# The first stage's u projection in seven products, its squares moved to the out-projection, and a bank order for the out-projection

**Trace summary.** The page is one execution under the profiler, slowest core; times in us unless marked ns, Lnnn a source line. Parts: engine busy times, 40 slices in busy tenths (PEclk is TensorE's granted clock), DMA queues, the critical chain, the costliest instruction groups (busy, mean ns, idle before and its releaser), DMA issues.

```text
span 1888.7 us, 30839 instructions; the slowest of 8 cores (1886.4 to 1888.7 us)
## 1 busy us (share of the span) xinstructions
PE 1853.7 (98%) x8989; PEld 873.5 (46%) x9164; DVE 1531.9 (81%) x2224; ACT 817.3 (43%) x1612; POOL 78.4 (4%) x152
## 2 busy tenths in 40 slices
PE   8999999999999999999999999999999999999997
PEld 4444444444444444444444444444444444444446
DVE  4398668976999868999768986799679997799975
ACT  6633256533444315444156533655244442444432
POOL 0000000000000000000000000000000000000000
PEclk9999999999999999999999999999999999999999
DMA  8744544353444434444544454343434444455562
GB/s 181 179 76 82 90 73 82 71 112 68 90 90 90 90 67 90 90 89 85 96 70 76 79 100 79 68 83 75 84 73 90 90 90 80 78 103 104 107 134 90
DMA packets 38782, 172.00 MB, mean 91 GB/s; under 512 B 2912, under 2 KB 19424, under 8 KB 20448
## 3 DMA queue, kind: packets, MB, share of 16 engines
q0 software_dynamic: 21312, 151.00, 44.1%
q1 hardware_dynamic: 17312, 19.03, 3.2%
HBM read 312.63 MB, written 8.39 MB: 170 GB/s over the span
## 4 chain that ended last, share of the span: by engine, by line
PE 90%; DVE 4%; issue 3%; ACT 2%; DMA 1%; DVEq 0%; ACTq 0%; SPq 0%
PE bank L681 41%; PE bank L568 15%; PE bank L750 12%; PE bank L500 7%; PE bank L639 3%; PE bank L633 3%; PE bank L743 3%; PE bank L416 2%; PE bank L782 2%; PE bank L559 2%; DVE x_sb L1466 1%; ACT sq L821 1%; DVE hT L1161 1%; DMA x_sb<-x 1%; DVE acc L1156 1%
## 5 line engine op out<-in xcount | busy, mean ns | idle before, releaser
L681 PE MATMUL bank<-side 128*128 128x512 bf16 x1508 | 370.5, 379 | 5.1 <-DVE x_sb L1466 3.2
L750 PE MATMUL bank<-y_sb,wslot 128*128 128x512 bf16 x1351 | 297.3, 379 | 1.3
L681 PE MATMUL bank<-hT,wslot 128*128 128x512 bf16 x1002 | 259.0, 379 | 1.2
L681 PEld LDWEIGHTS bank<-side 128*128 128x128 bf16 x1536 | 149.3, 98 | 186.4 <-issue 8.6
L750 PEld LDWEIGHTS bank<-y_sb,wslot 128*128 128x128 bf16 x1376 | 134.6, 98 | 162.4
L821 ACT ACTIVATE sq<-x_sb 128x512 f32<-128x512 f32 (+1 forms) x126 | 77.7, 616 | 298.4 <-DVE x_sb L1466 272.7
L1033 ACT ACTIVATE gx<-bank 128x512 f32<-128x512 f32 x128 | 76.5, 597 | 292.6 <-PE bank L681 292.6
L1156 DVE TENSOR_TENSOR acc<-acc,sq 128x512 fp32r<-128x512 f32 (+1 forms) x126 | 85.1, 676 | 93.4 <-ACT sq L821 93.4
L681 PEld LDWEIGHTS bank<-hT,wslot 128*128 128x128 bf16 x1024 | 99.9, 98 | 120.9 <-issue 1.0
L1521 POOL DMA_DIRECT2D wslot<-wt x133 | 70.2, 528 | 1620.9 <-PE bank L681 721.0
L568 PE MATMUL bank<-side 128*128 128x512 bf16 x561 | 135.4, 379 | 1.1 <-DVE bank L1270 0.2
(11 more groups left out here) (157 smaller groups left out, 2817.1 us busy)
## 6 DMA issues: line engine op xcount, KB each, us to landing
wslot<-wt POOLq DMA_DIRECT2D x133, 1024.0 KB, 8.9
x_sb<-x SPq DMA_DIRECT2D x8, 1024.0 KB, 16.3
gx<-wt POOLq DMA_DIRECT2D x6, 1024.0 KB, 9.9
out<-x_sb SPq DMA_DIRECT2D x9, 512.0 KB, 12.4
wslot<-wt POOLq DMA_DIRECT2D x8, 512.0 KB, 9.6
out<-x_sb SPq DMA_DIRECT2D x14, 256.0 KB, 2.6
wsb_sb<-wsb SPq DMA_DIRECT2D x2, 1024.0 KB, 8.7
side<-wt POOLq DMA_DIRECT2D x1, 1024.0 KB, 18.1
```

Of the source, the lines that this page charges most:

```text
L681: i = e.matmul(banks[b][:, :], lhsT=left[:, u, k, :], rhs=right[:, k, :], start=(fresh and k == 0), stop=(k == 3), skip_group_check=True)
L750: i = e.matmul(banks[b][:, :], lhsT=W[:, dd, c, :], rhs=y_sb[:, c, tb * TB:(tb + 1) * TB], start=(c == 0), stop=(c == KI - 1))
```

**Starting point.**

| what | before |
|---|---|
| median of 3 runs | 1891.04 us |
| time of the profiled execution | 1890.32 us |
| its span, slowest core | 1888.7 us |
| TensorE matmuls busy | 1853.7 us (98%) |
| VectorE busy | 1531.9 us (81%) |
| ScalarE busy | 817.3 us (43%) |
| granted TensorE clock, slowest core | 0.998 |
| TensorE's share of the chain that ended last | 90% |

**Task.**

```python
def mixer_a(h, w_in, v_norm_g, w_s, b_s, w_out):
    u, v, z = jnp.split(h @ w_in, 3, axis=-1)            # each (b, s, 2048)
    v = rmsnorm(v, v_norm_g)
    vc = v.reshape(b, s // CHUNK, CHUNK, A_GROUPS, D_INNER // A_GROUPS)
    ws = jnp.where(causal[None], w_s, 0)                  # (8, 128, 128), lower-triangular
    mixed = jnp.einsum("gts,bnsgc->bntgc", ws, vc) + bias
    y = u * mixed * jax.nn.silu(z)
    return y @ w_out

def mixer_b(h, w_in, w_conv, w_out):
    bg, cg, xs, z = jnp.split(h @ w_in, 4, axis=-1)      # each (b, s, 2048)
    conv = causal_conv3(cg * xs, w_conv)
    y = bg * conv * jax.nn.silu(z)
    return y @ w_out

def reference(x, ...):
    for i in range(4):
        h = rmsnorm(x, norm_g[i])
        x = x + (mixer_a if i % 2 == 0 else mixer_b)(h, ...)
    return rmsnorm(x, final_g)
```

**Change tried.** Three things are done. In the first stage, u is computed together with z by the seven products that the later stages of mixer A use; the code of the first stage's own u/z groups is deleted. The squares of the other half's x and the adds to their sum move from those groups into the out-projection of the first stage: three rows beside each of its blocks 0 to 5, with the two root matmuls after blocks 4 and 7, the scaling of hT three rows a block from block 5 on, and the four sums of hT in blocks 11 and 12. The running sum of the stage's own half is kept in another buffer until its last row. Out-projection blocks of every stage but the last take the PSUM banks in a fixed order of their own. At the very end the first sum matmul of the last block is issued after row 2 in place of row 1.

```diff
+OUT_BANKS = (4, 1, 3, 7, 0, 5, 2, 6)
 M_ORDER = ((0, 0), (1, 1), (1, 0), (0, 1))
 Y_ORDER = ((0, 0), (1, 1), (0, 1), (1, 0))
-UZ_ORDER = (("u", 0, 0), ("u", 0, 1), ("m", 0, 0), ("m", 0, 1), ("u", 1, 0), ("m", 1, 0), ("u", 1, 1), ("m", 1, 1))
+ROOT_BLOCKS = (4, 7)
...
+def other_half(b):
+    return range(3 * b, min(3 * b + 3, 2 * KD))
...
+def scaled_rows(s, b):
+    if s:
+        return range(2 * b, min(2 * b + 2, 2 * KD))
+    return range(3 * (b - 5), min(3 * (b - 4), 2 * KD)) if b >= 5 else range(0)
...
-                    for t in range(NTB if g == 7 else 0):
+                    for t in range(NTB if s and g == 7 else 0):
...
-                for g in range(0 if s else 8):
-                    self.weight_sums(s, "z", g)
-                    self.load((s, "uz", g))
-                    for part, bank in (("a1", BA), ("a2", BA), ("e", BE), ("b1", BB), ("b2", BB), ("b3", BB), ("c", BC)):
-                        self.take((s, part, "z", g), bank[0])
-                    for i, (m, jj, tb) in enumerate(UZ_ORDER):
...
-                for i in range(2 * KD if s == 0 else 0):
-                    self.norm(s, T + (i // KD) * TB, i % KD)
-                self.bank = 4
+                self.bank = 0
...
-                            self.take((s, "o", k, tb))
+                            self.take((s, "o", k, tb), OUT_BANKS[(2 * k + tb) % 8])
                             self.norm(s, p * T + tb * TB, k)
+                            b = 2 * k + tb
+                            for i in other_half(b) if s == 0 else ():
+                                self.norm(0, T + (i // KD) * TB, i % KD)
+                            if s == 0 and b in ROOT_BLOCKS:
+                                t = ROOT_BLOCKS.index(b)
+                                self.take((0, "root", t), OUT_BANKS[(b + 4) % 8])
+                                self.root[0, t] = len(self.root) + 1
...
+        def running_sum(sx, g0, k):
+            if sx == 0 and g0 < T and k < KD - 1:
+                return conv[:, g0:g0 + TB]
+            return acc[(g0 // TB) % 2][:, :].bitcast(F32R)
...
-                        if s:
...
-                            continue
-                        Z11, Z12, Z21, Z22 = (W[:, jj, 1, 4 * kh:4 * kh + 4, :] for jj in range(2) for kh in range(2))
-                        S = zsum[g % 2]
-                        def product(part, left, right, fresh):
-                            b, _ = N.psum[s, part, "z", g]
+                        S = uzsum[g % 2]
...
-                        def u_group(jj, tb):
-                            b = bank_for((s, "u", 2 * g + jj, tb))
-                            for k in range(KD):
-                                i = e.matmul(banks[b][:, :], lhsT=W[:, jj, 0, k, :], rhs=hT[:, k, tb * TB:(tb + 1) * TB], start=(k == 0), stop=(k == KD - 1))
-                            i.then_inc(full[b], 1)
-                        bank_for((s, "a1", "z", g))
-                        product("a1", Z11, hq[0][0], True)
...
-                        e.wait_ge(wsum_vec, N.wsum[s, "z", g, 0])
-                        product("e", S[:, 0], hsum[0], True)
-                        u_group(0, 0)
-                        wait_emptied((s, "a1", "z", g))
...
-                        product("b1", S[:, 1], hsum[1], False)
-                        product("a2", Z12, hq[1][0], False)
-                        u_group(0, 1)
...
+                        m1(0)
+                        m1(1)
+                        m5(0)
+                        m2(0)
+                        m6(0)
+                        m5(1)
+                        m6(1)
+                        e.wait_ge(wb_done, uz_count(s, g))
                         if g == 0:
-                            wait_emptied((s, "v", 3, NTC - 1))
+                            wait_emptied((s, "b3", "v", 1, 3) if s else (0, "v", 3, NTC - 1))
...
-                        wait_emptied((s, "b1", "z", g))
-                        e.wait_ge(wsum_vec, N.wsum[s, "z", g, 2])
-                        product("b2", S[:, 2], hsum[2], False)
-                        e.wait_ge(wsum_vec, N.wsum[s, "z", g, 3])
-                        product("c", S[:, 3], hq[1][1], False)
+                        m_group(1, 1)
+                        m7(0)
+                        m7(1)
+                        m3(0)
+                        m2(1)
+                        m4(0)
+                        m_group(1, 0)
+                        m3(1)
+                        m4(1)
+                        for t in range(NTB if s and g == 7 else 0):
+                            make_root((s, "root", t), s - 1, o * T + t * TB, TB)
                         m_group(0, 1)
-                        u_group(1, 0)
-                        wait_emptied((s, "b2", "z", g))
-                        product("b3", Z22, hsum[3], False)
-                        m_group(1, 0)
-                        u_group(1, 1)
-                        for t in range(NTB if g == 7 else 0):
-                            make_root((s, "root", t), s, o * T + t * TB, TB)
-                        m_group(1, 1)
...
+                            if s == 0 and 2 * k + tb in ROOT_BLOCKS:
+                                t = ROOT_BLOCKS.index(2 * k + tb)
+                                make_root((0, "root", t), 0, T + t * TB, TB)
...
-                        if final and k:
+                        if final and k == 2:
+                            last_sums(0)
+                        if final and k > 1:
                             last_sums(k - 1)
...
+                if s == 1 and n == N.ssv[s, 0, 0]:
+                    e.wait_ge(sum_done, N.add[0, TB, KD - 1])
...
-                    for g in range(0 if s else 8):
-                        def next_square(i):
-                            if 1 <= g <= 6 and 3 * (g - 1) + i < 2 * KD:
-                                n = 3 * (g - 1) + i
-                                t0, k = T + (n // KD) * TB, n % KD
-                                e.wait_ge(x_in[t0 // PC], 16)
-                                e.wait_ge(x_in[t0 // PC + 1], 16)
-                                square(s, t0, TB, k)
...
-                        silu_for(2 * g, 0, banks[b][:, :]).then_inc(emptied[b], 1)
-                        next_square(0)
...
-                        next_square(2)
-                        for t in range(NTB if g == 7 else 0):
-                            make_root((s, "root", t), o * T + t * TB, TB)
...
+                            b = 2 * k + tb
+                            for i in other_half(b) if s == 0 else ():
+                                t0 = T + (i // KD) * TB
+                                e.wait_ge(x_in[t0 // PC], 16)
+                                e.wait_ge(x_in[t0 // PC + 1], 16)
+                                square(0, t0, TB, i % KD)
+                            if s == 0 and b in ROOT_BLOCKS:
+                                t = ROOT_BLOCKS.index(b)
+                                make_root((0, "root", t), T + t * TB, TB)
...
-                a, c = (g0 // TB) % 2, g0 % TB
+                c = g0 % TB
+                before = running_sum(sx, g0, k - 1)[:, c:c + n].bitcast(F32)
...
-                e.tensor_tensor(out=acc[a][:, c:c + n].bitcast(F32R), in0=acc[a][:, c:c + n], in1=sq[(m - 1) % 2][:, 0:n], op=ALU.add).then_inc(sum_done, 1)
+                e.tensor_tensor(out=running_sum(sx, g0, k)[:, c:c + n], in0=before, in1=sq[(m - 1) % 2][:, 0:n], op=ALU.add).then_inc(sum_done, 1)
...
-                        z_weight_sums(0, 0)
+                        for i in range(4):
+                            uz_weight_sum(0, 0, i)
...
-                    bg = 0
...
                             e.tensor_tensor(out=x_sb[:, k, g0:g0 + TB], in0=banks[b][:, :], in1=x_sb[:, k, g0:g0 + TB], op=ALU.add).then_inc(emptied[b], 1)
                             add_square(s, g0, TB, k)
-                            if 4 <= k < 6:
-                                hidden_sums(s + 1, 2 * (k - 4) + tb)
+                            b = 2 * k + tb
+                            for i in other_half(b) if s == 0 else ():
+                                add_square(0, T + (i // KD) * TB, TB, i % KD)
+                            first = 8 if s else 11
+                            if first <= b < first + (4 if s else 2):
+                                for i in range(1 if s else 2):
+                                    hidden_sums(s + 1, (b - first) * (1 if s else 2) + i)
                             if not is_a(s + 1) and (k, tb) == (7, 0):
                                 for i in range(4):
                                     weight_sum(s + 1, 0, i)
                             if is_a(s + 1) and k >= 6:
                                 v_weight_sum(s + 1, 0, 2 * (k - 6) + tb)
-                            for _ in range(2):
-                                if bg < 2 * KD:
-                                    if bg % KD == 0:
-                                        e.wait_ge(root_done, N.root[s, bg // KD])
```

(192 more changed lines are left out.)

2 lines of the change are left out of this document (removed).

**Estimate beforehand.** The prediction took TensorE, busy in 98% of the span, to bound the kernel. Its terms were 1891.0 - 7.4 + 8.5 - 4.5 = 1887.6 us; it predicted 1887.5 us, 8 in 10 between 1879 and 1895.

**After the run.** New time over old: 1.0021, so close to no change.

The changed kernel takes 1894.65 us (median of 17 runs) against 1890.87 us before, in runs taken beside them: a ratio of 1.0021, with a 95% interval of 1.0013 to 1.0028. It is slower by a little under 4 us. In some executions the cores of one die run at a lower clock and take longer; the ratios leave these out, and without them no time given here moves by more than 0.4 us.

A forecast was written before the change was run, and what follows sets the result against it.

The forecast's parts named there:

- u in seven products saves 7.4 us in the first stage: First stage's u/z groups: taking the second stage's scheme, 104.87 us against 112.27, takes off 7.4 us.
- The bank order and the earlier last sum save 4.5 us: Starts of two gated-convolution stages (3.2 us of waits) and the end (1.6 of 2.7): 4.5 us counted as saved.
- The first out-projection and the second stage's start: VectorE finishes late in the first out-projection; TensorE waits about 9 us at the second stage in place of 0.6: +8.5 us.
- VectorE some 13 us later: First out-projection: VectorE finishes its hidden and weight sums some 13 us later, from added running-sum adds and waits for squares.
- the 0.95 us gap: Each first out-projection block: VectorE waits 0.95 us for ScalarE's square; the fixed order keeps the moved adds from filling it.
- The 14 moved adds: First out-projection: fourteen more running-sum adds on VectorE, near 0.67 us each back to back, 9.4 us.
- The first two blocks: Blocks 0 and 1 of the first out-projection: VectorE waits for several squares in a row, about 3 us more.
- TensorE absorbs part by its first products: Second stage's start: TensorE's first products absorb part of VectorE's some 13 us, leaving a wait of about 9 us.
- its way to the other side: First out-projection: squares nearer 0.95 us than 0.67 each, and the roots' waits stop TensorE: 6 us more, ending at 1894 us.

**Why the prediction was wrong.**

The prediction was 1887.6 us, a small gain, with a range of 1879 to 1895; the kernel became slower, 1894.65 us. That is just inside the range, but the direction is wrong. By its parts:

- *u in seven products saves 7.4 us in the first stage.* Right: the groups went from 112.27 to 104.38 us (7.89, of which 0.66 is the two root matmuls that moved away).
- *The bank order and the earlier last sum save 4.5 us.* Right: all that follows the second stage's v takes 4.56 us less; the two gated-convolution stages that follow an A stage take 1.35 and 1.33 less, the last stage's end 1.06. This is read from the traces; no run has the bank order or the earlier sum by itself.
- *The first out-projection and the second stage's start cost 8.5 us*: VectorE some 13 us later, less what TensorE absorbs by its first products. This is the step that failed: they cost 15.8 us (8.64 in the out-projection, 7.19 in the v that follows), and the 7.3 us more turn the gain into the loss. VectorE was 15.5 us later, TensorE absorbed 1.3 of it in place of about 4.5, and a slow clock added 1.6.

The main cause of the measured outcome is the order of VectorE's list, and of ScalarE's with it, in the first out-projection. In each block from the third on VectorE adds the block to x, stands 0.95 us (once 1.94) until ScalarE has squared the result, and only then does the moved adds, scalings and sums, which need none of that square. Most of the first ten blocks take it 4.2 to 4.6 us against TensorE's 3.45, and by the last one it is 9 us behind. With the same work, but in each block the add of its own square put last and ScalarE's square behind those of the other half, the kernel took 1878.03 us, 16.6 us less, and every wait of TensorE there was gone. It was thus not the amount of work: VectorE had room for all of it. The moved adds alone are about half of the cost: with them left out the kernel took 1886.95 us, and the second stage still waited 5.43 us, with nothing new left in VectorE's list but the scaling that starts only at block 5 and the sums of hT bunched in two blocks, each behind the same 0.95 us.

The prediction saw the 0.95 us gap and that the order keeps the adds out of it. Its sum came out too small in three terms:

- *VectorE some 13 us later* was 15.5: its add of the last block came 55.70 us after the start of the out-projection before and 71.25 after. The 14 moved adds took 11.3 us and not 9.4, since they start 0.80 us apart and not 0.67: ScalarE may be only two squares ahead. The first two blocks cost 3.3 us, near the 3 that were forecast. Block 5 cost 1.0 us that was not in the sum, as ScalarE made the first root, with a table load of 1.28 us, ahead of the square for which VectorE waited.
- *TensorE absorbs part by its first products*, about 4.5 us of the 13 by the sum, was 1.3 us. Nine products of 0.86 us stand ahead of the one that needs VectorE's last sum, but TensorE got through only four: the fifth started 59.2 us after the start of the out-projection before and 73.4 after, 14.2 later. It needs ScalarE's copy of the first product's bank, and in ScalarE's list that copy stands behind the square of the out-projection's last block, which waits for VectorE. The wait of 5.93 us is put down to ScalarE in the profile, but ScalarE had itself stood still for 2.75 us for VectorE's add.
- *The clock was not in the sum.* After the waits of 2.45 and 5.93 us TensorE's granted clock was 0.50, that is 1.2 GHz of 2.4. With the waits filled by useless matmuls it stayed at 1.00 and the second stage's v took 1.6 us less. The first drop cost nothing, as VectorE was later still.

TensorE also stood 1.64 and 2.45 us before the two root matmuls. That is the same lateness seen earlier and no further cost, as VectorE had no wait for TensorE from the first block's add to the last one's. The prediction had such waits only as its way to the other side, which named 1894 us. They came, 4.1 us in place of 6; that its number is so near is in part luck, for it kept the 4.5 us absorbed and had no slow clock.

The Trainium skill, page "TensorE: Matmul & The Clock Gate", section "Architectural detail: the array is 16× 32×32, not 1× 128×128", says that ScalarE and VectorE take their instructions strictly in order. The trace agrees: 0.95 us of idle VectorE in block after block with independent work next in its list, and ScalarE's copy held behind a square that waited.

The move was still the right idea: with the other order it gave 1878.03 us. With it undone alone (squares back in the u/z groups, u in seven products and the bank order kept) the kernel took 1885.05 us: in the groups VectorE had no room (busy 103.4 of their 111.5 us, and 14.00 of 14.00 in the fullest stretch), and u's seven products saved almost nothing (112.27 to 111.52).

**What to carry to other kernels.**

When work is moved to an engine with a fixed list, count not only its busy time but the round trips in that list: put independent work between an instruction that another engine must answer and the one that needs the answer. At a stage's boundary, follow every engine that the next stage's first instructions need; a copy that stands behind the last item of a late engine's work is as late as that item. If TensorE's clock falls behind a pause, the pause costs more than its length, but only where TensorE would not wait for something later anyway.

**What the runs showed of the hardware.**

The clock did not fall behind every pause. On the slowest core of the changed kernel it was 1.00 after a wait of 1.76 us (248.30 to 251.70) and 0.50 to 0.52 after 2.45 and 5.93 us, with four matmuls in 1.86 us in place of 1.03. The length of the pause did not settle it: in the same execution six cores were slow behind the wait of 2.45 us and two (cores 2 and 7) stayed at 1.00. Matmuls of no use in the pauses kept it at 1.00.
